# Second half of each expert's down weights moved from ScalarE's DMA queue to the end of SyncE's

## The diff under test

ScalarE keeps asking for D(e,0). D(e,1) is asked for by SyncE, after the four requests for U(e+2) and a wait for the end of down(e-1). A wait on down weights that stood in the middle of the last round of up requests goes. For the last two experts SyncE has no up weights left to ask for; it still asks for D(E-2,1), ahead of the last expert's down weights.

```diff
         def moe_sync(sp):
             def one(e, h, pair, first, last):
-                if isinstance(e, int) and e + 2 >= E:
-                    return
-                for c_ in range(4):
-                    if isinstance(e, int) and e == E - 3 and c_ == 1:
-
-                        sp.wait_ge(S("down_done"), e * 2)
-                    sp.wait_ge(S("up_done"), e * 4 + c_ + 1)
-                    sp.dma_start(up_part((upA, upB)[h], c_), up_src(e + 2, c_)
-                                 ).then_inc(S(f"up{'AB'[h]}_in{c_}"), 16)
+                if not (isinstance(e, int) and e + 2 >= E):
+                    for c_ in range(4):
+                        sp.wait_ge(S("up_done"), e * 4 + c_ + 1)
+                        sp.dma_start(up_part((upA, upB)[h], c_), up_src(e + 2, c_)
+                                     ).then_inc(S(f"up{'AB'[h]}_in{c_}"), 16)
+                if not first and not last:
+                    sp.wait_ge(S("down_done"), e * 2)
+                    sp.dma_start(down_part(wdn, 1), down_src(e, 1)).then_inc(S("down_in1"), 16)
             over_experts(sp, one)
...
                     if not second:
                         act.wait_ge(S("combine"), e * 3)
                     rows_high()
-                    if not last:
-                        load_down(1)
                 act.wait_ge(S("glu"), e * 2 + 2)
```

## What the kernel has to compute

```python
def expert_block(args):
    eid, tk, wt = args
    xb = t[tk]
    uu = xb @ w_up[eid] + b_up[eid]           # 1024 -> 2048
    glu = jnp.minimum(uu[:, :D_FF], SWIGLU_LIMIT)
    lin = jnp.clip(uu[:, D_FF:], -SWIGLU_LIMIT, SWIGLU_LIMIT)
    act = glu * jax.nn.sigmoid(SWIGLU_ALPHA * glu) * (lin + 1.0)
    yb = act @ w_down[eid] + b_down[eid]      # 1024 -> 1024
    return yb * wt[:, None].astype(yb.dtype)
```

## Where the time went without the edit

| what | value |
|---|---|
| median of three runs | 1247.53 us |
| the profiled execution's own time | 1240.56 us |
| its span | 1238.8 us |
| TensorE busy | 1169.4 us (94%) |
| TensorE idle before products of regionB's up weights, on their DMA | 28.0 us |
| the same, regionA | 4.1 us |
| bytes moved | 442.28 MB, mean 357 GB/s |

### One profiled run, no edit

The page is one execution under the profiler, slowest core; times in us unless marked ns, Lnnn a source line. Parts: engine busy times, 40 slices in busy tenths (PEclk is TensorE's granted clock), DMA queues, the critical chain, the costliest instruction groups (busy, mean ns, idle before and its releaser), DMA issues.

```text
span 1238.8 us, 15553 instructions
## 1 busy us (share of the span) xinstructions
PE 1169.4 (94%) x6202; PEld 615.7 (50%) x6202; DVE 445.6 (36%) x748; ACT 225.8 (18%) x335; POOL 36.5 (3%) x90
## 2 busy tenths in 40 slices
PE   6999999998999999999998989898999899898994
PEld 4788879897343444434343434334343434343431
DVE  3544676723232233333222233322233232222225
ACT  5454254513101010000101010100000010101012
POOL 2001600000000000000000000000000000000000
PEclk9999999997899999999999999998999999998998
DMA  8650515368989999999999999999999999999991
GB/s 302 234 208 1 174 34 186 136 272 340 404 359 428 429 429 429 427 429 429 428 429 429 428 429 428 428 430 427 429 429 428 428 429 428 430 426 427 429 426 66
DMA packets 49842, 442.28 MB, mean 357 GB/s; under 512 B 3915, under 2 KB 16787, under 8 KB 25200
## 3 DMA queue, kind: packets, MB, share of 16 engines
q1 hardware_dynamic: 40032, 312.75, 61.3%
q10 hardware_dynamic: 8720, 125.85, 23.9%
q0 software_dynamic: 1056, 3.21, 0.7%
HBM read 438.06 MB, written 3.73 MB: 357 GB/s over the span
## 4 chain that ended last, share of the span: by engine, by line
PE 89%; DMA 4%; DVE 2%; another core or an unknown queue 2%; issue 1%; ACT 1%; POOL 0%; SPq 0%; DVEq 0%; POOLq 0%
PE ps L423 36%; PE ps L437 17%; PE ps L318 15%; PE ps L408 7%; PE ps L452 4%; DMA regionB<-in_w_up 4%; PE ps L430 2%; PE ps L415 1%; PE ps L1710 1%; PE ps L1521 1%; PE ps L1495 1%; PE ps L1667 1%; PE ps L1726 1%; PE ps L459 1%
## 5 line engine op out<-in xcount | busy, mean ns | idle before, releaser
L423 PE MATMUL ps<-regionB,regionP 128*64 128x512 f32 x1024 | 251.9, 637 | 28.0 <-DMA regionB<-in_w_up 28.0
L423 PE MATMUL ps<-regionA,regionP 128*64 128x512 f32 x1024 | 227.0, 595 | 4.1 <-DMA regionA<-in_w_up 4.1
L437 PE MATMUL ps<-regionD,regionP 128*64 128x512 f32 x992 | 218.1, 592 | 0.0
L707 DVE SCALAR_TENSOR_TENSOR regionP<-ps,regionP 128x1024 f32<-128x1024 f32 (+1 forms) x96 | 117.1, 1275 | 168.9 <-PE ps L452 168.9
L694 DVE TENSOR_TENSOR roundedP<-ps,roundedP 128x512 fp32r<-128x512 f32 x32 | 22.1, 692 | 392.7 <-ACT roundedP L583 392.7
L423 PEld LDWEIGHTS ps<-regionB,regionP 128*64 128x64 f32 x1024 | 71.8, 145 | 163.6 <-issue 132.7
L437 PEld LDWEIGHTS ps<-regionD,regionP 128*64 128x64 f32 x992 | 71.1, 137 | 143.1 <-issue 143.1
L423 PEld LDWEIGHTS ps<-regionA,regionP 128*64 128x64 f32 x1024 | 70.6, 137 | 141.3 <-issue 133.5
L586 ACT ACTIVATE regionP<-ps 128x1024 f32<-128x1024 f32 x32 | 32.8, 1024 | 395.4 <-PE ps L423 395.4
L408 PE MATMUL ps<-regionP 128*128 128x128 f32 x768 | 90.9, 280 | 2.4 <-DVE regionP L656 2.4
L408 PEld LDWEIGHTS ps<-regionP 128*128 128x128 f32 x768 | 89.5, 196 | 2.5 <-issue 2.5
(11 more groups left out here) (270 smaller groups left out, 1001.5 us busy)
## 6 DMA issues: line engine op xcount, KB each, us to landing
regionA<-in_w_up SPq DMA_DIRECT2D x64, 2048.0 KB, 42.6
regionB<-in_w_up SPq DMA_DIRECT2D x64, 2048.0 KB, 48.3
regionD<-in_w_down ACTq DMA_DIRECT2D x60, 2048.0 KB, 15.3
regionA<-in_w_in SPq DMA_DIRECT2D x4, 2048.0 KB, 13.9
regionB<-in_w_mk SPq DMA_DIRECT2D x4, 1024.0 KB, 9.5
regionD<-in_w_mv SPq DMA_DIRECT2D x4, 1024.0 KB, 21.4
regionD<-in_w_out SPq DMA_DIRECT2D x4, 1024.0 KB, 12.4
regionD<-in_w_mq SPq DMA_DIRECT2D x4, 1024.0 KB, 4.9
```

What stands on the lines that cost most here:

```text
L423: ins = pe.matmul(ps[64 * half:64 * half + 64, n_, :], XTe[:, k, SLOTS * h:SLOTS * h + SLOTS], w[:, k, 1024 * half + 512 * n_:1024 * half ...
L437: ins = pe.matmul(ps[64 * n_:64 * n_ + 64, 4, :], lin[:, k, :], w[:, k, 512 * n_:512 * n_ + 512], start=(k == 0), stop=(k == KT - 1))
L707: ins = dve.scalar_tensor_tensor(sum_, v_, g, sum_, ALU.mult, ALU.add)
```

## Forecast, written ahead of the run

The prediction took transfers at about 429 GB/s to bound the expert loop. A start 6.7 us later near the end, minus 1.2 us, plus some 1.5 us, summed to 7 us; it forecast 1254.5 us, range 1247 to 1262.

## Measured

New time over old: 1.0081, so slower.

| | before | after |
|---|---|---|
| median (lowest to highest) of nine runs each | 1244.96 us (1241.32 to 1248.55) | 1253.7 us (1251.04 to 1257.22) |
| ratio after to before | | 1.0081, 95% interval 1.0067 to 1.0095 |
| profiled execution, span | 1240.56 us, 1238.8 us | 1251.83 us, 1250.1 us |
| TensorE's waits for up weights | 28.0 + 4.1 us | 0.0 us |
| TensorE's waits for down weights | 0.0 us | 39.5 us |

The change makes the kernel about 10 us slower (0.0081 of 1244.96), between 8.3 and 11.8 us by the interval.

What follows compares the result with a forecast made beforehand.

Steps and rivals of the forecast that it cites:

- their rate stays at 429 GB/s: Expert loop, from slice 13 nearly to the end: transfers hold about 429 GB/s, and the pace stays 29.3 us per expert.
- TensorE's waits go from up weights to down weights: Expert loop: the second down half lands only after four up chunks, so TensorE's stall moves from up chunks to it.
- The prediction's rival: Expert loop: second down halves arrive before use, up chunks gain share, stalls shrink; about 1238 us; faster by over 0.3%: 0.12.
- The prediction put the whole loss at the end: End of the kernel: the pace per expert stays, but TensorE runs further behind the transfers; 7 us in sum.
- land near 1188 us: Second half of expert 29's down weights: 8.9 MB or 20.8 us remain behind it, transfers ending at about 1209 us.
- The term for this start: Start of expert 30's down product: 21.5 us of work after the landing, so 1209.7 instead of 1203.02, 6.7 us later.
- The 1.5 us that the prediction added for slow products and a lost share: Near the end: slow products after the stall (6.62 against 3.65 us) and a share lost to other down weights, some 1.5 us.
- a small wait on the last weights: Last down product, 8.20 instead of 7.04 us: its small wait falls away, minus 1.2 us.

## Looking back

### Why the prediction was right, and where it missed

**The cause.** The kernel became about 10 us slower because the second half of each expert's down weights lands behind four up chunks that TensorE needs later. The experts count from 0 to 31; take the second half of the product with expert 28's down weights, where the last wait for weights ended after the change. When TensorE began it, 421.0 MB had moved; in the kernel before it was 415.7 MB. The 5.3 MB between them are 12.3 us at 428 GB/s, and this half began 12.9 us later, counted from the first down product. With the request moved ahead of one of the four up chunks, 418.3 MB had moved, the half began 7.1 us later than before the change, and the ratio of the times was 1.0040; moved ahead of two, from expert 12 on, it was 416.5 MB, 2.1 us and 0.9998. Moved ahead of two from the first experts on, the ratio was 1.0041, as the transfers then stood nearly still for 10 us at the start of the loop. So the place in the queue is the cause, not the queue or the engine that asks.

**The rate holds, the stall moves.** The prediction said that the transfers bind the loop, that their rate stays at 429 GB/s, and that TensorE's waits go from up weights to down weights. The plateau stayed at 428 to 430 GB/s, the waits for up weights went from 32.1 us to none, and those for down weights from none to 39.5. The total of waits grew by only 7.4 us, and it isn't the measure of the loss: the transfers pace this loop, and a stall only shows the slack that TensorE has against them. The prediction's rival, in which up chunks gain, the down halves still arrive in time and the kernel gets faster, came half true: up chunks landed 24.2 and 29.9 us after their request instead of 42.6 and 48.3, but the second down halves no longer arrived before their use.

**A loss once, not per expert.** The prediction put the whole loss at the end, as TensorE's distance behind the transfers. With the change kept for experts 1 to 23 and taken back for the last seven the time was 1.0016 of before (1.0000 to 1.0033): TensorE needs 53.8 us for two experts (from 346.57 to 400.38 us, ahead of any stall in the kernel before) where their transfers take 58.7, and makes up the lag once it is let. With it taken back for the last two only, nothing came back (905.2 us from the first down product to the end, 904.9 with the full change).

**Missed: which stall is the last.** The prediction let the second half of expert 29's down weights, with four down chunks behind it, land near 1188 us and TensorE wait for it. The landing was about right: the transfers run dry between 1185 and 1190 us. But TensorE came to that half only at 1192.7 us and didn't wait. Its last stall was on the same half of expert 28, and ended at 1162.01 us; it stalled mostly once in two experts (14 waits in 30 experts), as it had on up weights before. From there it needed 30.7 us of its own work, the gather for the next pair and a slow product after the stall among it. This set the start of the product with expert 30's down weights at 1214.16 us, where the prediction had 1209.7. The term for this start was 6.7 us and measured 11.1. The 1.5 us that the prediction added for slow products and a lost share belong to the same stretch, so it had 8.2 us for these 11.1.

**Missed: the last down product.** The prediction took 8.20 us instead of 7.04 for a small wait on the last weights, which would go. But in the kernel before the transfers had ended at 1209 us, 6.7 us ahead of this product, and after the change, with the weights in for 10 us, it took 8.79. The length goes with the granted clock: 0.86 of full speed in that stretch before, 0.81 after, against 1.00 in the down product ahead of it in both. So the 1.2 us that were to be saved were 0.6 us more, and no run shows that the change is the reason of these.

**The sum.** 11.1 + 0.6 us, less 0.4 between and behind these pieces, is the 11.3 us between the spans, 1238.8 and 1250.1. Counted from the first down product on it is 12.6 us, as the work ahead of it was 1.3 us shorter in the profile after (345.25 and 346.57 us). The prediction had 7 us. The medians give 8.7 us between them, the ratio of the runs 10 us. That the predicted time, 1254.5 us, lay so close to the measured 1253.7 is in part luck: the loss was taken too small, and the median of before came out 2.6 us lower over nine runs (1244.96) than over the first three (1247.53), from which the prediction counted.

**The hole near the end was not the cause.** After the change the transfers stand almost idle for 7 us at 1185 to 1195 us and end some 6.5 us later. It looks like the loss and is near its size. But TensorE is busy all through it, and when the last two down halves were asked for by ScalarE again the hole shrank to 4 us and nothing was won.

### What to carry to other kernels

In a loop that is paced by transfers, put requests into a queue in the order in which the consumer needs the data; a chunk that stands behind others needed later can set the consumer back, once, and it shows at the end of the loop. Here each of those others was worth 5 to 6 us, about its transfer time, but not from the first on: four cost 12.9 us at the last stall, three 7.1, two 2.1. Count what has moved when the consumer passes a fixed point late in the loop, and compare that number between two kernels: it tells a worse order (more MB) from slower transfers (the same MB, later). Holding back requests to get a better order can leave the queue empty where no backlog stands yet: with the request ahead of two up chunks from the first experts on, that cost about 6 us at the start of this loop.

### What the runs showed of the hardware that had not been expected

The last down product, 32 matmuls, follows the same waits of 0.40 and about 2.2 us in all these kernels, and yet took 8.79 us in the kernel after and 7.09 us with the request ahead of one up chunk; in the other six profiles it was 8.20 to 8.78. Busy times of the stretch in the kernel before, in the kernel after and with one up chunk fewer (TensorE, weight loads, VectorE, ScalarE, GpSimd; then granted clock, DMA share, GB/s):

```profile
1215.90:1224.10 8.20, 8.20 (x34) 2.45 (x32) 2.50 (x3) 0.00 (x0) 0.00 (x0) 0.86 0.00 0
```

```profile
1226.60:1235.40 8.80, 8.80 (x34) 2.61 (x32) 2.93 (x3) 0.00 (x0) 0.00 (x0) 0.81 0.00 0
```

```profile
1223.40:1230.50 7.10, 7.10 (x34) 2.21 (x32) 2.94 (x3) 0.00 (x0) 0.00 (x0) 1.00 0.00 0
```

At full clock (1.00, the 2.4 GHz level) it takes 7.1 us; a mean of 0.81 over the stretch, some of it at 1.2 GHz, costs 1.7 us more. TensorE did the same work ahead of it in both (busy for 1.79 and 1.77 us of the 4 us before, at 1.00). So differences of under 2 us at the end of this kernel, in one profile, should not be read as an effect of an edit.
